# Two attention stages of a two-layer diffusion backbone: units taken in pairs instead of one at a time

**Trace summary.** How to read it: one execution, slowest core, us unless ns; L and a number is a source line. 1 busy time by engine, 2 the same in 40 slices (tenths; PEclk the granted TensorE clock), 3 DMA queues, 4 the chain that set the end, 5 groups by cost and what they waited for, 6 DMA issues and landing times.

```text
span 3043.5 us, 45759 instructions
## 1 busy us (share of the span) xinstructions
PE 2964.2 (97%) x18991; PEld 2778.1 (91%) x18991; DVE 1581.7 (52%) x2462; ACT 945.5 (31%) x1628; POOL 995.5 (33%) x553
## 2 busy tenths in 40 slices
PE   8999999999999988999999999999999999999998
PEld 7999999899888876999999999999999878798997
DVE  7556666794646665567667683212123357421223
ACT  4212112353454455321121232212122236522222
POOL 0333333323322214333333333222222234444442
PEclk9999999999999999999999999999999999999999
DMA  6334454323320032243434432211211210223222
GB/s 238 124 119 140 128 142 131 101 69 119 110 68 15 8 95 77 90 132 132 139 114 144 135 107 64 69 56 62 70 57 56 76 49 2 73 95 97 91 91 70
DMA packets 126380, 285.29 MB, mean 94 GB/s; under 512 B 40239, under 2 KB 57567, under 8 KB 126047
## 3 DMA queue, kind: packets, MB, share of 16 engines
q1 hardware_dynamic: 123294, 275.91, 28.6%
q10 hardware_dynamic: 2880, 6.47, 0.5%
HBM read 270.73 MB, written 15.10 MB: 94 GB/s over the span
## 4 chain that ended last, share of the span: by engine, by line
PE 92%; DVE 3%; ACT 2%; issue 1%; DMA 1%; SPq 0%; POOL 0%; ACTq 0%; DVEq 0%; POOLq 0%
PE psum L1784 79%; PE psum L1951 2%; PE psum L2053 2%; PE psum L2032 2%; PE psum L2039 2%; DVE o_acc L1611 1%; PE psum L1936 1%; PE psum L1992 1%; PE psum L1971 1%; PE psum L1958 1%; PE psum L1806 0%; PE psum L1917 0%; DMA h<-in_xT 0%; PE psum L1934 0%; PE psum L1981 0%
## 5 line engine op out<-in xcount | busy, mean ns | idle before, releaser
L906 POOL TENSOR_TENSOR wl<-raw,wh 128x1024 fp32r<-128x1024 f32 (+1 forms) x326 | 831.7, 2551 | 1688.7 <-ACT wh L987 1687.7
L1784 PE MATMUL psum<-uh,wh 128*128 128x256 f32 (+5 forms) x2704 | 660.3, 325 | 8.5 <-POOL wl L906 4.1
L1784 PE MATMUL psum<-uh,wl 128*128 128x256 f32 (+5 forms) x2704 | 656.4, 324 | 0.0
L1784 PE MATMUL psum<-ul,wh 128*128 128x256 f32 (+5 forms) x2704 | 656.0, 324 | 0.0
L1784 PE MATMUL psum<-ah,wh 128*128 128x386 f32 (+4 forms) x2192 | 595.9, 344 | 5.8 <-POOL wl L906 4.4
L1784 PE MATMUL psum<-ah,wl 128*128 128x386 f32 (+4 forms) x2192 | 591.2, 342 | 0.0
L1784 PE MATMUL psum<-al,wh 128*128 128x386 f32 (+4 forms) x2192 | 589.2, 341 | 0.0
L1532 DVE SCALAR_TENSOR_TENSOR ada_product<-ada_w,cb 128x1024 f32<-128x1024 f32 x256 | 478.2, 1868 | 5.1
L1784 PEld LDWEIGHTS psum<-uh,wh 128*128 128x128 f32 (+1 forms) x2704 | 450.2, 189 | 31.4 <-issue 9.5
L1784 PEld LDWEIGHTS psum<-ul,wh 128*128 128x128 f32 (+1 forms) x2704 | 450.5, 189 | 19.1
L1784 PEld LDWEIGHTS psum<-uh,wl 128*128 128x128 f32 (+1 forms) x2704 | 448.1, 188 | 19.8
(11 more groups left out here) (251 smaller groups left out, 2377.2 us busy)
## 6 DMA issues: line engine op xcount, KB each, us to landing
raw<-in_w SPq DMA_DIRECT2D x264, 512.0 KB, 3.7
ada_w<-in_ada_w SPq DMA_DIRECT2D x128, 512.0 KB, 3.7
raw<-in_w SPq DMA_DIRECT2D x64, 448.0 KB, 3.6
spill<-cacc ACTq DMA_DIRECT2D x16, 384.0 KB, 2.3
scale_w<-in_scale_w SPq DMA_DIRECT2D x8, 512.0 KB, 14.5
ada_start<-in_ada_w SPq DMA_DIRECT2D x8, 512.0 KB, 14.4
ada_w<-bias_final SPq DMA_DIRECT2D x16, 256.0 KB, 3.1
h<-in_xT SPq DMA_DIRECT2D x8, 384.0 KB, 14.5
```

The lines of the kernel that those rows point to most:

```text
L906: nc.gpsimd.tensor_tensor(wl[n % SPLIT_SLOTS][:, 0:k * w], raw[n % RAW_SLOTS][:, 0:k * w], wh[n % SPLIT_SLOTS][:, 0:k * w].bitcast(f32), A ...
L1784: ins = nc.tensor.matmul(pair[0:w, lo:hi], wt[n % SPLIT_SLOTS][:, k * w:(k + 1) * w], xt[:, k, cols], start=first, stop=last)
```

**Starting point.**

| what | value |
|---|---|
| median of three runs | 3046.68 us (3045.57 to 3047.08) |
| the profiled execution | 3045.36 us, span 3043.5 us |
| TensorE busy (products) | 2964.2 us, 97% of the span |
| VectorE busy | 1581.7 us, 52% |
| ScalarE busy | 945.5 us, 31% |
| GpSimd busy | 995.5 us, 33% |
| from 2488 to 2608 us, the odd attention | TensorE 113.1, VectorE 82.97, ScalarE 81.05, GpSimd 55.09 us of 120 |
| from 1106 to 1196.8 us, with the even attention | TensorE 75.07, VectorE 66.1, ScalarE 58.26, GpSimd 36.69 us of 90.8 |

**Computes.**

```python
# even layer: latents
s = concat([q . k_window * scale + bias (masked), q . k_ctx * scale], -1)
p = softmax(s, -1)
o = p_window . v_window + p_ctx . v_ctx
# even layer: context tokens
p = softmax(qc . kc * scale, -1);  o = p . vc
# odd layer: block n of 128 queries, keys of blocks n-1, n, n+1 that exist
s_win = where(ok, q_n . k_n * scale, -1e30)
s = concat([s_win, q_n . kc * scale, sink], -1)
p = softmax(s, -1)[without the sink]
o = p_win . v_win + p_ctx . vc
```

**Patch.** The order becomes, for k = 0, 2, 4, ...: S of units k and k+1, O of units k-4 and k-3, PT of units k-2 and k-1. Transposed probabilities get two buffers. A unit of 512 keys or fewer has its scores in banks 0 and 1 (even unit) or 2 and 3 (odd unit), and its transposes in banks 4 and 5 or 2 and 3. A pair of wide units has its scores side by side in six banks, so that its products are cut at bank borders, and its transposes in banks 6, 0, 3 (even unit) and 2, 5, 1 (odd unit). Each engine's program follows the new order; ScalarE copies a wide unit's tail in two instructions. The diff, cut:

```diff
 def attention_products(units):
     items = []
-    for k in range(len(units) + PT_LAG):
-        late = units[k - PT_LAG:k - PT_LAG + 1] if k >= PT_LAG else []
-        items += [("PT", u) for u in late]
-        items += [("S", u) for u in units[k:k + 1]]
-        items += [("O", u) for u in late]
+    for k in range(0, len(units) + 4, 2):
+        items += [("S", u) for u in units[k:k + 2]]
+        items += [("O", u) for u in units[max(k - 4, 0):max(k - 2, 0)]]
+        items += [("PT", u) for u in units[max(k - 2, 0):k]]
     return items
...
-        probT_e = nb("probT_e", [P, 8, P])
+        probT_e = [nb("probT_e", [P, 8, P]), stats[:, 0:8 * P].rearrange("p (c q) -> p c q", q=P)]
...
+        def wide(u):
+            return u >= 24 and 0 < (u - 24) // KD < 3
+
+        SCORE_BANKS = {(0, 0): (0, 1), (0, 1): (3, 4), (1, 0): (1, 2), (1, 1): (4, 5)}
+        PT_BANKS = [(6, 0, 3), (2, 5, 1)]
...
             elif kind == "S":
-                place[x] = (0, 4) if x[1] >= 24 else (2 * (x[1] % 2), 2)
+                place[x] = (2 * (x[1] % 2), 2)
             elif kind == "PT":
-                place[x] = (4, 3 if x[1] >= 24 else 2 if x[1] < 16 else 1)
+                place[x] = (2 if x[1] % 2 else 4, 1 if 16 <= x[1] < 24 else 2)
...
-            before[x] = list(dict.fromkeys(tenants[b] for b in banks if b in tenants))
+            if x[0] in ("S", "PT") and wide(x[1]):
+                p = x[1] % 2
+                banks = PT_BANKS[p] if x[0] == "PT" else SCORE_BANKS[p, 0] + SCORE_BANKS[p, 1]
+            before[x] = list(dict.fromkeys(tenants[b] for b in banks if b in tenants and not (x[0] == "S" and tenants[b] == ("S", x[1] - 1))))
+            if x[0] == "PT" and wide(x[1]) and x[1] % 2:
+                before[x] = [y for y in before[x] if y[0] != "S"]
...
+        def first_score(u, a_):
+            return 512 * 3 * a_ + 5 * P * (u % 2) if wide(u) else 512 * (2 * (u % 2) + a_)
...
+        def score_parts(u, a_):
+
+            at = first_score(u, a_)
+            for col, n, k in attention(u, a_)[1]:
+                cut = min(n, -(at + col) % 512 or n)
+                yield at + col, k[:, 0:cut]
+                if cut < n:
+                    yield at + col + cut, k[:, cut:n]
...
 # ScalarE
                 elif x[0] == "S":
                     u = x[1]
-                    if u - PT_LAG >= first_unit(u) and last_of_group(u - PT_LAG):
-                        y_high(("O", u - PT_LAG))
...
-                    exponential(u, 0)
-                    if u + 1 < first_unit(u) + PT_LAG:
+                    if u < first_unit(u) + 4:
+                        exponential(u, 0)
                         exponential(u, 1)
+                    elif u % 2:
+                        exponential(u - 1, 0)
+                        exponential(u - 1, 1)
                 elif x[0] == "PT":
...
-                        lo, hi = dve_tiles(u), 2 * width(u) // P
-                        nc.scalar.activation(probT(u)[:, lo:hi, :], banks_of(x)[:, lo * P:hi * P].rearrange("p (c q) -> p c q", q=P),
-                                             ACT.Copy).then_inc(pt_act, 1)
-                    if u + PT_LAG - 1 <= last_unit(u):
-                        exponential(u + PT_LAG - 1, 1)
-                elif x[0] == "O" and last_of_group(x[1]) and x[1] + PT_LAG > last_unit(x[1]):
+                        for c in range(4, 2 * width(u) // P, 4):
+                            n = min(c + 4, 2 * width(u) // P)
+                            ins = nc.scalar.activation(probT(u)[:, c:n, :], transposed(u, c, n).rearrange("p (c q) -> p c q", q=P), ACT.Copy)
+                        ins.then_inc(pt_act, 1)
+                    b = u + (3 if u % 2 == 0 else 2)
+                    if first_unit(u) + 4 <= b <= last_unit(u):
+                        exponential(b, u % 2)
+                elif x[0] == "O" and last_of_group(x[1]):
                     y_high(x)
...
 # VectorE, scores
+                    if wide(u) and u % 2 == 0:
+                        dve.wait_ge(product_done, number[("S", u + 1)] + 1)
                     for a_ in range(2):
...
-                    if u != first_unit(u):
+                    if u % 2 == 0 and u > first_unit(u) or u == first_unit(u) + 1:
                         inverse(u - 1)
                 elif x[0] == "PT":
                     u = x[1]
+                    if u == last_unit(u) - 1:
+                        inverse(u + 1)
+                    copy_transposed(u)
+                    if u % 2 == 0 and u + 2 < last_unit(u):
+                        inverse(u + 2)
...
 # TensorE, transposes
                         for c in range(n):
-                            ins = nc.tensor.transpose(pair[:, P * (n * a_ + c):P * (n * a_ + c + 1)],
-                                                      prob(u, a_)[:, P * c:P * c + P], ident[:, :])
-                            if x in pt_act_no and n * a_ + c + 1 == dve_tiles(u):
+                            j = n * a_ + c
+                            if wide(u) and u % 2 and j in (0, 4) and ("S", u + 2) in number:
+                                pe.wait_ge(max_done, 2 * (u + 2) + 1 + j // 4)
+                            ins = nc.tensor.transpose(transposed(u, j, j + 1), prob(u, a_)[:, P * c:P * c + P], ident[:, :])
+                            if x in pt_act_no and j == 3:
                                 ins.then_inc(pt_first, 1)
```

More of the change, by code:

```diff
@@ L31 @@
 NEG = -1e30
-PT_LAG = 3
-PROBS = PT_LAG + 1
+PROBS = 4
 V_TILES = 9
@@ L272, in build @@
         c_cols, scale_one = sb("c_cols", [P, KD, 2]), sb("scale_one", [P, KD])
-        sumsq = sb("sumsq", [P, T])
-        std = sb("std", [P, T])
+        stats = sb("stats", [P, 2 * T])
+        sumsq, std = stats[:, 0:T], stats[:, T:2 * T]
         rstd = sb("rstd", [P, TU])
@@ L302, in build @@
         last_prob_o = fb("last_prob_o", [P, 2, 5 * P + 2])
+        probT_o = [fb("probT_o0", [P, 10, P])]
         guard.close()
@@ L338, in build @@
         prob_o = [ob(f"prob_o{i}", [P, 2, 5 * P + 2]) for i in range(PROBS - 1)] + [last_prob_o]
-        probT_o = ob("probT_o", [P, 10, P])
+        probT_o.append(ob("probT_o1", [P, 10, P]))
         guard.close()
@@ L608, in width, with scores, transposed @@
             return P * len(attention(u, 0)[2])
-        def scores(x, a_):
-            pair = banks_of(x)
-            return pair[:, 1024 * a_:1024 * a_ + width(x[1])] if x[1] >= 24 else pair[:, 512 * a_:512 * a_ + width(x[1])]
+        def first_score(u, a_):
+            return 512 * 3 * a_ + 5 * P * (u % 2) if wide(u) else 512 * (2 * (u % 2) + a_)
+        def scores(u, a_):
+            return psum[:, first_score(u, a_):first_score(u, a_) + width(u)]
+        def score_parts(u, a_):
[5 more added lines that the diff above has]
+                    yield at + col + cut, k[:, cut:n]
+        def transposed(u, first, last):
+            b = PT_BANKS[u % 2][first // 4] if wide(u) else place["PT", u][0] + first // 4
+            return psum[:, 512 * b + P * (first % 4):512 * b + P * (first % 4 + last - first)]
         def prob(u, a_):
@@ L625, in probT @@
         def probT(u):
-            return (probT_e if u < 24 else probT_o)[:, 0:2 * width(u) // P, :]
-        def dve_tiles(u):
-            return 4
+            return (probT_e if u < 24 else probT_o)[u % 2][:, 0:2 * width(u) // P, :]
         def out_bank(x):
@@ L970, in _ @@
                         norm_heads(u - 1)
-                elif x[0] == "PT" and x[1] == last_unit(x[1]) + 1 - PT_LAG:
+                elif x[0] == "PT" and x[1] == last_unit(x[1]) - 1:
                     norm_heads(last_unit(x[1]))
@@ L998, in exponential @@
             def exponential(u, a_):
+                act.wait_ge(neg_max, u + 1)
+                if u >= 24:
+                    act.wait_ge(sink_set, u - 23)
                 p = prob(u, a_) if u < 24 else prob_o[u % PROBS][:, a_, 0:width(u) + 1]
@@ L1246, in _ @@
                     u = x[1]
-                    if u - PT_LAG >= first_unit(u) and last_of_group(u - PT_LAG):
-                        y_high(("O", u - PT_LAG))
-                    act.wait_ge(neg_max, u + 1)
-                    if u >= 24:
-                        act.wait_ge(sink_set, u - 23)
-                    exponential(u, 0)
-                    if u + 1 < first_unit(u) + PT_LAG:
+                    if u < first_unit(u) + 4:
+                        exponential(u, 0)
                         exponential(u, 1)
+                    elif u % 2:
+                        exponential(u - 1, 0)
+                        exponential(u - 1, 1)
                 elif x[0] == "PT":
@@ L1260, in _ @@
                             act.wait_ge(dny_lo, 2)
-                        lo, hi = dve_tiles(u), 2 * width(u) // P
-                        nc.scalar.activation(probT(u)[:, lo:hi, :], banks_of(x)[:, lo * P:hi * P].rearrange("p (c q) -> p c q", q=P),
-                                             ACT.Copy).then_inc(pt_act, 1)
-                    if u + PT_LAG - 1 <= last_unit(u):
```

(27 more changed lines are left out.)

**Predicted.** TensorE was taken to set the pace in both attentions; eight wide pairs losing some 11 us and 8 even and 8 odd pairs of 512 keys gaining some 8 us made +3 us, 3049 us, range 3041 to 3059 us.

**Outcome.** About level: a run takes 0.26% more time than it did.

| | time | ratio to before, 95% interval |
|---|---|---|
| before | 3046.88 us, median of 8 runs | |
| changed kernel | 3055.06 us, median of 8 runs | 1.0026 [1.0018, 1.0035] |

What follows compares the result with a forecast made beforehand.

Steps and rivals of the forecast that it cites:

- The loop of a wide pair: Wide pairs: next scores wait for ScalarE's copies behind its exponentials, closing a loop of 9.1 us against 7.69 us before.
- Its price: Eight wide pairs lose about 1.4 us each, some 11 us, as TensorE idles between the transposes and next scores.
- The pairs of 512 keys: Both attentions, 8 even and 8 odd pairs: 6.2 us a pair becomes about 5.7, some 8 us gained.
- the context units: Units held by VectorE's work, expected to stay where they are.
- The gaps: TensorE loses 0.17 us at each change of product kind; three changes instead of six save about 0.5 us a pair.
- The sum: Whole kernel: +11 - 8 = +3 us, 3049 us, within 0.2% of the time before.
- the largest chance: Whole kernel: 0.50 for a time within 0.2% of before, against 0.20 faster and 0.30 slower.
- that case: Slower, 3059 us, chance 0.30: 512-key units gain nothing through late copies; wide pairs lose 11 us and a little more.

**Why the prediction was right, and where it was off in size.**

**The cause.** The change loses 8.2 us (3055.06 against 3046.88 us): in pairs by itself, the even attention makes the kernel 6.6 us faster and the odd one 13.4 us slower. The odd one loses because in its pairs of 640 keys, the wide ones, the next scores use PSUM banks of the transposes just made, and ScalarE copies these out only behind three exponentials and an eviction. With ScalarE's copies moved ahead of the exponentials (and one of VectorE's reciprocals moved to suit), the kernel took 3044.42 us, as long as before the change (ratio 0.9993 [0.9984, 1.0003]). That is about two thirds of what the odd attention costs: with only the even attention in pairs the kernel took 3039.42 us, 5.0 us less still. The rest stays because a wide pair then takes 8.28 us, in a loop of TensorE's products and one copy, and 7.69 us before the change.

**The loop of a wide pair: right.** The forecast was that scores, reductions, exponentials and copies close into a loop of 9.1 us in place of the 7.69 us of two units. The trace has 9.07 or 9.08 us for five of the eight pairs (the first took 9.45, two ran partly at a lower clock), and the terms agree within about 0.2 us: 2.6 us of scores (2.5 forecast), 1.94 until the exponential (1.94), 1.64 for two of them (1.7), and so on. TensorE waited 15.7 us for ScalarE's copies, at the nine scores from the first wide pair to the pair behind them; before, it waited 0.6 us for them.

**Its price: too low.** Eight pairs were to lose 11 us; the stretch lost 14.9 us. The periods explain 11.1, the lower clock in two pairs 2.8 more, and the rest is the first pair and the somewhat quicker first units before. What the forecast put at nothing is the clock: it let TensorE idle in each pair, 1.95 us as it came, and priced the products behind at full clock. Two pairs began at a lower granted clock (means of 0.64 and 0.73 over their first 4.7 and 6.3 us, so a mix of the 1.2 and 2.4 GHz levels) and took 10.74 and 10.26 us. The Trainium skill, "TensorE: Matmul & The Clock Gate", section "A second HAM failure mode: psum-queue depth-cycling", tells of a kernel in which short idle times between groups of products, as it cycles through PSUM, make the clock go back and forth between two levels; this case's trace agrees in part: 1.98 us of idle stood before the pair at 0.64, but 1.95 us stood also before pairs at full clock. The pair behind the wide ones lost another 2.5 us (9.72 against 7.27 us). Of these, 1.5 us are again the clock, 0.71 over its first 5.9 us: with only the odd attention in pairs, the same pair kept full clock and took 8.25 us. The other 1.0 us is left to the wide transposes and values that it still holds behind the same queue; this was not tested by itself.

**The pairs of 512 keys: near the total by luck, put in the wrong stage.** The forecast was 0.5 us for each of 8 even and 8 odd pairs (from 6.2 to 5.7 us), 8 us, and nothing for the context units. The even attention gained 6.9 us in the trace, and with it alone in pairs the kernel took 3039.42 against 3046.02 us. Of that 3.1 us came from the six steady pairs (6.62 to 6.10 us, 0.52 each), and the other 3.8 us from the head of the stage, the context units and the end, where the forecast had put nothing. The odd stage has few steady pairs of 512 keys: the two at its end took 6.15 and 6.03 us for 6.45 before, 0.7 us together, and the rest stand at the stage's start or beside wide ones. At its start 3.5 us were gained, and the forecast's reason is the smaller part of it. Up to the first wide scores both traces with the old order take 26.3 and 26.4 us, with a stretch at a granted clock of 0.57 and 0.55 behind waits of 1.74 and 1.53 us; all three with the odd attention in pairs take 22.8 us at full clock. Three products in that stretch took 5.9 us and take some 3.2 us at full clock, so about 2.8 of the 3.5 us (estimate) are clock.

**The gaps: partly.** The forecast put the whole 0.5 us of a pair on gaps of 0.17 us between kinds. Two values now take 1.90 us for twice 1.02, two transposes 1.89 for 1.02 and 1.03, but two scores 2.23 for twice 1.07: 0.14 + 0.16 - 0.09, so 0.2 us a pair in all. The other 0.3 us are waits that went away: TensorE's products there did not follow each other without a wait, as the forecast had it, but the values of some units waited up to 0.36 us, mostly for VectorE's copy, so that two units took 6.62 us and not 6.2. That 0.5 us came out is luck. The Trainium skill, "TensorEngine Tiling (Array Packing)", section "Tiling Modes", says that changing the tiling mode drains TensorE; scores, values and transposes here use three different tile shapes, and the trace agrees as far as a gap in the weight loads (0.17 us, 0.33 before values) stands at a change of kind and not between two products of one kind of values or transposes. Between two scores the loads pause 0.40 us without a change of shape, so such gaps don't all belong to the change of kind.

**The sum.** +11 - 8 = +3 us was forecast, +8.2 measured: inside the range, but beyond the 0.2% to which the largest chance went. It came out slower, though not for the reason given for that case (units of 512 keys that gain nothing): they gained, and the wide pairs lost more. By the traces, 6.6 us apart, the even stage brought -6.9 and the odd stage +13.2 us: +14.9 for the wide pairs, +2.5 for the pair behind them, -3.5 at the start and -0.7 at the end. Against the forecast, the wide pairs and the one behind them cost 6.4 us more, some 4 of these by the clock, and the even stage gained 2.9 us more than its half of the 8; so two misses partly cancel. The medians lie 1.6 us further apart than the traces, and no trace shows where. The first output products behind the odd attention also met a granted clock of 0.55, which made that group 1.6 us longer (52.06 against 50.48). All three traces with the odd attention in pairs have the longer group (52.06 to 52.08 us), and neither of the others. Some 1.4 us came back behind them, and why was not traced.

**What to carry to other kernels.**

When two tenants are given the same PSUM banks to make a larger batch fit, draw the loop from one use of the banks to the next through every engine's program order, not through the engines' busy times: ScalarE was busy 5.2 of 9.08 us in a wide pair, and held TensorE all the same. In such a loop, put the copies that free banks ahead of work whose result is needed only a round later; here this gave back 10.6 us of the 15.6 that the odd attention in pairs cost (3055.06 against 3039.42 us). Batching itself is worth having where TensorE does not end up waiting in such a loop: 6.6 us in the even attention. And pairing the wide units did not pay even then, with 8.28 us for two against 7.69 one at a time.

**What the runs showed of the hardware that was not expected.**

The same idle time of 1.95 to 1.98 us before the scores was followed by a lower granted clock in three of six cases in the changed kernel's trace (0.64 from 2519.26 us, 0.73 from 2539.08, 0.71 from 2576.57) and by the full clock in the others (1.00 from 2558.41 us); with only the odd attention in pairs it was two of five. With waits of at most 1.18 us before the scores no wide pair of the eight fell. So a wait of fixed length has a price that varies from pair to pair: 9.08, 10.26 and 10.74 us for the same work. One trace of each kernel shows this, so how often it happens is open. And joining two products of one kind took the gap away for values and transposes (0.14 and 0.16 us a pair), but not for scores.
